# Indexed attention: the picked keys' mask is added to the position bias on GpSimd instead of to the scores on TensorE

### What is the reference?

```python
top_k = min(DSA_TOPK_MAX, S // 4)                      # 64
def step(args):                                        # for each 128 queries
    rel = jax.nn.relu(jnp.einsum('bqhd,bsd->bqhs', qi, k_idx32))
    score = jnp.einsum('bqh,bqhs->bqs', wi, rel)
    score = jnp.where((key_pos[None, :] <= t[:, None])[None], score, NEG)
    _, idx = lax.top_k(score, top_k)
    valid = idx <= t[None, :, None]
    c_sel = c_kv[b_ids, idx]
    ...
    # per head: softmax over the picked keys of q.k * scale + bias_table[rel_bucket(t - idx)], times v
```

### What was edited?

`masked_bias` is a ring of four heads of 384 columns, laid where the projections of the same stage stood. Once `pick` is there and the biases are loaded, GpSimd writes `bias + pick` for each of the 16 heads, in two adds (256 and 128 columns); for the fifth head and later it waits until VectorE has reduced the head that held the slot. VectorE reads the masked bias in its reduce and waits for four more adds at each pair. The identity products on PE, the rounded copy of the identity on VectorE and PE's waits for both are gone, and each pair's score products now start and end their own sums. The reduces, exponentials and norms keep their shapes and order.

```diff
         def pair_norm(dve, at, p):
-            if at.masked:
+            if at.name == "dsa":
...
-                if not at.masked:
+                if at.name != "dsa":
...
+        masked_bias, _ = place(u_at, "masked_bias", [P, 4, 3 * P])
...
-            lambda u: bias_d[:, u, :], lambda u: bias_d[:, u, P:2 * P], lambda u, x: -1.0,
-            (sm_d, pt_d, st_d), 6, ((bank[0], bank[1]), (bank[2], bank[3])), (bank[6], bank[7]), True)
+            lambda u: masked_bias[:, u % 4, 0:2 * P], lambda u: masked_bias[:, u % 4, 2 * P:3 * P],
+            lambda u, x: -1.0,
+            (sm_d, pt_d, st_d), 6, ((bank[0], bank[1]), (bank[2], bank[3])), (bank[6], bank[7]))
...
-            nc.vector.tensor_copy(ident_r[:], ident).then_inc(S("ident_ready"), 1)
...
-            for part in range(4):
-                dve.wait_ge(part_loaded[part], 32)
             for p in range(HEADS // 2 + 3):
                 if p < HEADS // 2:
+                    dve.wait_ge(S("bias_masked"), 4 * p + 4)
                     pair_reduce(dve, dsa, p)
...
+            for part in range(4):
+                pool.wait_ge(part_loaded[part], 32)
+            pool.wait_ge(S("pick_ready"), 1)
+            for u in range(HEADS):
+                if u >= 4:
+                    dsa.wait(pool, "max", 2 * u - 6)
+                slot = masked_bias[:, u % 4, :]
+                nc.gpsimd.tensor_tensor(slot[:, 0:2 * P], bias_d[:, u, :], pick[:, 0:2 * P].bitcast(F32),
+                                        ALU.add).then_inc(S("bias_masked"), 1)
+                nc.gpsimd.tensor_tensor(slot[:, 2 * P:3 * P], bias_d[:, u, P:2 * P],
+                                        pick[:, 2 * P:3 * P].bitcast(F32), ALU.add).then_inc(S("bias_masked"), 1)
...
-            def masks(p):
-                pe.wait_ge(S("pick_ready"), 1)
-                for j in range(2):
-                    nc.tensor.matmul(dsa.score_bank(2 * p + j)[:, 0:2 * P], ident_r[:], pick[:, 0:2 * P],
-                                     start=False, stop=False, skip_group_check=True)
-                    nc.tensor.matmul(dsa.score_bank(2 * p + j)[:, 2 * P:3 * P], ident_r[:], pick[:, 2 * P:3 * P],
-                                     start=False, stop=True, skip_group_check=True).then_inc(dsa.s["scores"], 1)
-
-            pe.wait_ge(S("ident_ready"), 1)
             pe.wait_ge(evac_done, k.tile0 + 8)
             for p in range(2):
                 pair_scores(pe, dsa, p)
-            for p in range(2):
-                masks(p)
             pe.wait_ge(evac_done, v.tile0 + 2)
             for p in range(HEADS // 2):
                 if p + 2 < HEADS // 2:
                     pair_scores(pe, dsa, p + 2)
-                    masks(p + 2)
                 pair_turn(pe, dsa, p)
```

### Where does the old version spend its time?

How to read it: one execution, slowest core, us unless ns; L and a number is a source line. 1 busy time by engine, 2 the same in 40 slices (tenths; PEclk the granted TensorE clock), 3 DMA queues, 4 the chain that set the end, 5 groups by cost and what they waited for, 6 DMA issues and landing times.

```text
span 1267.0 us, 27673 instructions
## 1 busy us (share of the span) xinstructions
PE 1237.5 (98%) x10502; PEld 1202.7 (95%) x10502; DVE 877.8 (69%) x1616; ACT 674.2 (53%) x1210; POOL 183.4 (14%) x203
## 2 busy tenths in 40 slices
PE   7999999999999989999999999999999999999997
PEld 7899999999999869999999999999999979999997
DVE  7687578777555869888755666867555797776443
ACT  7766355555433746555544555655444586655432
POOL 0343150000113325000011003200011105000100
PEclk9999899999999989999999999999999999999999
DMA  7323257765643235555654443655555523655552
GB/s 288 100 86 108 78 162 219 199 199 192 201 154 119 84 101 182 189 185 186 215 180 142 151 142 123 203 186 188 184 179 191 202 84 105 200 188 175 197 183 68
DMA packets 60599, 206.42 MB, mean 163 GB/s; under 512 B 6112, under 2 KB 14560, under 8 KB 60384
## 3 DMA queue, kind: packets, MB, share of 16 engines
q1 hardware_dynamic: 56192, 200.85, 49.1%
q10 hardware_dynamic: 4320, 4.35, 1.1%
HBM read 200.99 MB, written 4.19 MB: 162 GB/s over the span
## 4 chain that ended last, share of the span: by engine, by line
PE 90%; DVE 5%; ACT 2%; issue 1%; DMA 1%; POOL 0%; DVEq 0%; SPq 0%; ACTq 0%
PE bank L314 27%; PE bank L316 27%; PE bank L315 27%; DVE w_lo L270 1%; PE bank L1620 1%; PE bank L1610 1%; PE bank L1597 1%; DMA raw<-w_mix_in 1%; DVE cb L681 1%; ACT w_hi L261 0%; ACT sm_d L1684 0%; DVE sm_d L1638 0%; PE bank L1272 0%; PE bank L1324 0%; PE bank L1266 0%
## 5 line engine op out<-in xcount | busy, mean ns | idle before, releaser
L270 DVE TENSOR_TENSOR w_lo<-raw,w_hi 128x1024 fp32r<-128x1024 f32 (+1 forms) x358 | 457.8, 1280 | 195.1 <-ACT w_hi L261 193.9
L261 ACT ACTIVATE w_hi<-raw 128x1024 fp32r<-128x1024 f32 (+1 forms) x358 | 387.5, 1085 | 289.2 <-PE bank L316 282.5
L314 PE MATMUL bank<-x_hi,w_hi 128*128 128x256 f32 (+2 forms) x1784 | 515.0, 289 | 8.1 <-DVE x_lo L390 8.1
L316 PE MATMUL bank<-x_hi,w_lo 128*128 128x256 f32 (+2 forms) x1784 | 508.8, 285 | 0.0
L315 PE MATMUL bank<-x_lo,w_hi 128*128 128x256 f32 (+2 forms) x1784 | 508.6, 285 | 0.0
L314 PEld LDWEIGHTS bank<-x_hi,w_hi 128*128 128x128 f32 x1784 | 338.6, 190 | 10.5 <-DVE w_lo L270 8.1
L316 PEld LDWEIGHTS bank<-x_hi,w_lo 128*128 128x128 f32 x1784 | 338.6, 190 | 0.0
L315 PEld LDWEIGHTS bank<-x_lo,w_hi 128*128 128x128 f32 x1784 | 337.7, 189 | 0.4
L314 PE MATMUL bank<-m_hi,w_hi 128*128 128x256 f32 x512 | 144.1, 281 | 0.0
L315 PE MATMUL bank<-m_lo,w_hi 128*128 128x256 f32 x512 | 144.1, 281 | 0.0
L316 PE MATMUL bank<-m_hi,w_lo 128*128 128x256 f32 x512 | 144.1, 281 | 0.0
(11 more groups left out here) (325 smaller groups left out, 1703.0 us busy)
## 6 DMA issues: line engine op xcount, KB each, us to landing
raw<-w_up SPq DMA_DIRECT2D x88, 512.0 KB, 4.3
raw<-w_mlp_up SPq DMA_DIRECT2D x64, 512.0 KB, 4.3
raw<-w_mlp_down SPq DMA_DIRECT2D x64, 512.0 KB, 3.8
raw<-w_down SPq DMA_DIRECT2D x32, 704.0 KB, 4.1
raw<-w_mix_in SPq DMA_DIRECT2D x29, 512.0 KB, 4.2
raw<-w_moba_in SPq DMA_DIRECT2D x24, 512.0 KB, 3.9
raw<-w_swa_in SPq DMA_DIRECT2D x12, 512.0 KB, 3.3
raw<-w_mix_out SPq DMA_DIRECT2D x8, 512.0 KB, 3.2
```

Source lines behind the costliest of these rows:

```text
L261: nc.scalar.activation(w_hi[:, slot, 0:WIDTHS[g]], raw[:, slot, 0:WIDTHS[g]], ACT.Copy).then_inc(hi_ready, 1)
L270: nc.vector.tensor_tensor(w_lo[:, slot, 0:WIDTHS[g]], raw[:, slot, 0:WIDTHS[g]], w_hi[:, slot, 0:WIDTHS[g]].bitcast(F32), ALU.subtract).th ...
L314: nc.tensor.matmul(out, whi, xh, start=(chunk == 0), stop=False)
L316: mm = nc.tensor.matmul(out, wlo, xh, start=False, stop=end)
```

### How long did it take before?

| what | before |
|---|---|
| median of 3 runs | 1268.17 us (1266.02 to 1268.23) |
| profiled execution, its own time | 1268.75 us |
| span of the profile | 1267.0 us |
| PE busy | 1237.5 us (98%) |
| VectorE (DVE) busy | 877.8 us (69%) |
| ScalarE (ACT) busy | 674.2 us (53%) |
| GpSimd (POOL) busy | 183.4 us (14%) |
| chain that ended last | PE 90%, DVE 5%, ACT 2%, issue 1%, DMA 1% |

### What was predicted before the run?

The prediction took VectorE, busy 4.96 of 5.00 us, as the limit in indexed attention. Before's 1268.2 plus 2.6 for the late start plus 0.8 for PE's clock gave 1271.6 us, range 1268.8 to 1276.5.

### What happened to the run time?

Run time went up by 0.66%.

The changed kernel takes 1275.81 us (median of five runs; 1274.10 to 1277.09) against 1268.17 us before (also five runs). The ratio is 1.0066, with a 95% interval of 1.0055 to 1.0077: slower by 7.6 us. The forecast was a rise of 3.4 us; its range held the time.

What follows compares the result with a forecast made beforehand.

Steps and rivals of the forecast that it cites:

- the identity products were off the path: Start of indexed attention: PE's identity products gate only the first reduce's 0.67 us, so removing them should buy little.
- the late start: First pairs of indexed attention: waiting for GpSimd's adds, 2.4 us a pair, delays the first norm 2.0 us; 2.6 us taken.
- PE's clock: PE idle for most of 1026.5 to 1031.5 us might get a lower clock; 0.8 us added for that chance.
- the term that was left out: GpSimd's adds in indexed attention: counted only as delaying the masked bias, with no size for slowing VectorE's own instructions.
- the spread of GpSimd's own times: GpSimd's squares before the change, 613 to 1592 ns, median 1069: taken to put a pair's adds at 1.8 to 3.2 us.
- a slow GpSimd: Later case at the first pairs: GpSimd's adds take 3.2 us a pair and the first norm is 3.6 us late.
- the strongest way to no loss: Adds at 1.8 us a pair, delay mostly hidden in the exponentials' wait, lighter PE returning the rest: 1267.9 us.

### Why the direction was right and the size was not

**The main cause.** GpSimd's adds stall VectorE's norms. A norm is the four instructions by which VectorE divides a pair of heads by its sums; the stage, from the pick to the last pair's norm, took 25.20 us before, and VectorE sets its pace. The norms read and write the same memory as GpSimd's adds, and while the adds run, a norm takes 1.9 to 2.2 us instead of 1.01 us, in five pairs: 9.97 - 5.05 = 4.92 us of the 7.76 us that the stage lost. The first pairs' wait for GpSimd accounts for 1.74 us more, and waits for ScalarE and for PE before the last pair, with PE's clock halved, for 0.97. With the adds put beside the kernel before, read by nobody, the kernel took 1273.31 us instead of 1267.53, its norms were as slow or slower (1.9 to 2.4 us), and the stage grew by 5.75 us; with the adds cut down to the first four heads, which end before the first norm, every norm took 1.01 us and the kernel 1269.15 us.

**What the mechanism is.** In these traces the two engines take turns by whole instructions. In the first norm of the changed kernel VectorE's four instructions spread over 2.11 us, each ending 0.08 to 0.15 us after the end of an add, while GpSimd went through its adds of 0.72 and 0.50 us without a pause; its wide add never took more than 0.73 us in that kernel. It is not always VectorE that gives way: with the adds beside the kernel before, one wide add that began inside a split of a weight piece on VectorE took 1.71 us. When the norm also wrote out a row sum, it took 0.48 and 0.34 us per instruction, slower than the 0.35 and 0.28 us of the plain form by itself, but the same under the adds as after them. PE's clock did not do it: with idle products that kept the granted clock at 1.00, five norms still took 1.90 to 2.18 us. The Trainium skill, "SBUF — State Buffer", section "Who interferes with whom", states that VectorE and GpSimd share a pair of memory ports, which whoever comes first holds for its whole instruction while the other blocks; that a multiplication by a scalar between two tiles of that memory can take this pair, and its form that also writes out an accumulator can't; and that an instruction of VectorE with two inputs from there contends with one of GpSimd that reads there. The traces agree: 1.01 us of norm became 2.11 under the adds, the accumulating form didn't change, and the split of a weight piece, which has two such inputs, grew from 1.22 to 2.32 us where it met them. That it is the ports which are contended for is the skill's account; the runs show which forms stall and which don't.

**Right: the identity products were off the path.** The prediction said that VectorE, busy 4.96 of 5 us, sets the pace, so that taking work from PE buys little: at most the 0.67 us by which the products held up the first reduce. With the products gone and no adds at all, the kernel took 1266.35 us against 1267.53, a ratio of 0.9994 with an interval that includes 1 (0.9985 to 1.0004), and the stage was 0.15 us shorter. Even the 0.67 us were not worth having, because ScalarE's table load held up the first exponential until 2.4 us after the start of the pick with the products and without them.

**Right: the late start.** The prediction put the first norm 2.0 us later if a pair takes GpSimd 2.4 us. A pair took 2.2 us, and the first norm came 6.09 us after the start of the pick instead of 4.35: 1.74 us. With the adds for four heads alone the stage grew by 1.59 us. The chain was right, pair by pair; the 2.6 us that the sum took for it were about 0.9 us too many.

**Right: PE's clock.** The prediction added 0.8 us for a chance that PE, idle at the start, would be granted half its clock. It was: PE was busy 1.34 of 5 us, and in the next 5 us the granted clock was 0.52. With PE kept at full clock by idle products the stage was 0.77 us shorter, though the time, 1276.15 us, does not show it. That 0.8 and 0.77 agree is luck, as 0.8 was a price already weighed by its chance.

**Wrong: the term that was left out.** The step that failed is the price of GpSimd's adds. The prediction counted them only as the time at which the masked bias arrives, and took VectorE's own work in the loop as a constant, so that what the adds do to VectorE's instructions stood in the sum at nothing. It read the spread of GpSimd's own times in the kernel before, 613 to 1592 ns for one square, in the same way: a slow GpSimd would supply late. In the changed kernel GpSimd's adds stayed near 0.73 and 0.50 us, the supply was never late after the second pair (GpSimd itself waited 6.2 us for free slots), and VectorE's norms doubled. That missing term, 4.9 us in the changed kernel and 5.5 us with the adds beside the kernel before, is more than the whole forecast rise of 3.4 us. The range up to 1276.5 us held the 1275.81 us by luck: the only later case that the prediction worked out was a slow GpSimd, and that did not happen.

The spread was a sign of the two engines blocking each other. Two of the four squares began inside a split on VectorE and took 1.52 and 1.59 us; the other two, with no split beside them, took 0.61 and 0.62 us. From the timeline of the kernel before, VectorE and GpSimd (one instruction to a window):

```profile
984.99 1.22 DVE L270 TENSOR_TENSOR w_lo<-raw,w_hi 128x1024 fp32r<-128x1024 f32 x1
985.15 1.52 POOL L2375 TENSOR_TENSOR sqd<-ds__133 128x256 f32<-128x256 f32 x1 [3.83 <-DVE ds__133 L2232]
986.46 1.30 DVE L270 TENSOR_TENSOR w_lo<-raw,w_hi 128x1024 fp32r<-128x1024 f32 x1
986.64 1.59 POOL L2375 TENSOR_TENSOR sqd<-ds__133 128x256 f32<-128x256 f32 x1
988.52 0.61 POOL L2375 TENSOR_TENSOR sqd<-ds__133 128x256 f32<-128x256 f32 x1 [0.29 <-DVE ds__133 L2232]
```

There GpSimd gave way. The question which of the two gives way should have been asked for the one on the path.

**Why the strongest way to no loss did not come about.** The prediction's best case for the change had GpSimd at its fastest, 1.8 us a pair, most of the delay hidden in VectorE's wait for the exponentials, and the lighter PE giving back the rest. GpSimd took 2.2 us a pair, and the first norm came 1.74 us late although that wait of 1.00 us was used up in full. At 1.8 us two pairs would have been there 0.8 us sooner, and the norm still some 0.9 us late (an estimate from these figures). The lighter PE gave back 0.15 us in the stage, and nothing in this case touched the stall of the norms.

### What carries over to other kernels?

Work given to an engine that looks idle is not free if its instructions and those of the engine that sets the pace block each other: before moving it, list the instructions of the bound engine that would run at the same time, and ask of each form whether it can be blocked. A cheap test is to put the moved work beside the old kernel with nobody reading its result; here that showed a stage 5.75 us longer, of a loss of 7.76 us, with no engine waiting for GpSimd. Taking work from PE, which is busy 98% of the whole run, gained nothing that could be measured in a stage where another engine sets the pace.

### What did the runs show of the hardware?

- In the changed kernel an add on GpSimd of two tiles of 128x256 took 0.73 us and of 128x128 0.45 to 0.58 us, started 0.68 and 0.41 us apart from the next when VectorE did not interfere. A stream of them made a norm of 1.01 us on VectorE last 1.9 to 2.4 us. Which engine gives way varies: a wide add that began inside a split on VectorE took 1.71 us, and a square of 128x256 1.52 or 1.59 us instead of 0.61.
- VectorE's reduce, with one input from PSUM and one from the memory of GpSimd's tiles, was not slowed by the adds: 278 to 425 ns in the changed kernel, as 281 to 425 ns before.
- The granted clock of PE fell to 0.50 after a stretch in which PE was busy 1.34 of 5 us, from 2.4 to 1.2 GHz, and stayed there until past 1040 us; it fell again from about 1047 to 1054 us. It also fell with the identity products still in place (to 0.50, after PE was busy 2.22 of 5 us) and with neither products nor adds (to 0.71 over 5 us, after 1.26 of 5 us), and did not with idle products put into the waits. The price of those two stretches, some 17 us at half clock, was only some 0.8 us, because VectorE set the pace.
